# Taps of three convolution chunks as ScalarE products in blocks of four that VectorE adds, GLU banks copied out, and an earlier LayerNorm

## The edit

GLU: ScalarE copies the matmul results of all four chunks out of their banks (two of them did before), and the first two tiles of values and keys wait for these copies. `low(12)` moves ahead of the reciprocal, and the cuts of pieces 13 to 15 stand elsewhere between the GLU steps. Convolution: VectorE does one chunk tap by tap (before: two). ScalarE multiplies the taps of three chunks into blocks of four taps, VectorE adds a block of 128x512 to the first block of the chunk, then the halves and the last two rows. GpSimd adds no taps. LayerNorm: all its steps stand ahead of the first attention step in the lists of VectorE and ScalarE, its two sums stand around the first half of `vals(3)` on TensorE, and `scores(1)` waits for them. The placement of the buffers in memory is left out of the diff.

```diff
...
 LO_DVE = [n for n in range(N_PIECES) if n not in LO_POOL]
-DVE_CT = 2
-PRODS = 12
+DVE_CT = 1
+BLOCK, PRODS = 4, 4
+NBLOCK = -(-TAPS // BLOCK)
...
+        first_0 = place("first_0", [P, BLOCK, NQ], F32, at + 2 * DA * 4)
...
+        graw = place("graw", [P, 4, NAG], F32, at - 2 * PC * 4)
...
-        prod = place("prod", [P, PRODS, NQ], F32, at)
+        prod = place("prod", [P, PRODS, BLOCK, NQ], F32, at - NAG * 4)
...
             a = N_ODD + j // 2 if j % 2 == 0 else j // 2
-            return c, j, cws[:, i:i + 1], u[:, c, a:a + NQ], cvo[:, c, :] if j % 2 else cv[:, c, TS:NTOK]
+            return c, j, cws[:, i:i + 1], u[:, c, a:a + NQ]
+        def first_block(c):
+            return (first_0, first_1)[c % 2]
...
-            taps_done = 0
-            def taps(count):
-                nonlocal taps_done
-                for _ in range(count):
-                    i = taps_done
-                    c, j, w, src, dst = tap_args(DVE_CT * TAPS + i)
-                    if j >= 2:
-                        pool.wait_ge(cp_p, i + 1)
-                        n = (c - DVE_CT) * (TAPS - 2) + j - 2
-                        if j >= 4:
-                            pool.wait_ge(cp_a, n - 1)
-                        pool.tensor_tensor(dst, dst, prod[:, i % PRODS, :], ALU.add).then_inc(cp_a, 1)
-                    if j == TAPS - 1:
-                        pool.wait_ge(cp_a, n + 1)
-                        pool.tensor_tensor(cv[:, c, TS:NTOK], cv[:, c, TS:NTOK], cvo[:, c, :], ALU.add).then_inc(cp_m, 1)
-                    taps_done += 1
...
                 if t < 2:
-                    pe.wait_ge(ag_a, 4)
+                    pe.wait_ge(ag_raw, 8)
                 elif t < 4:
...
                 if t < 2:
-                    pe.wait_ge(ag_a, 3)
+                    pe.wait_ge(ag_raw, 6)
                 elif t < 4:
...
                 if n == 1:
-                    pe.wait_ge(q_m, 2)
+                    pe.wait_ge(ln_v, 1)
+                    pe.wait_ge(ln_xc, 1)
                 pe.wait_ge(d_tt, 2 * n - 1 if n > 1 else 1)
...
             turn_keys(NT - 1)
+            pe.wait_ge(ln_cs, 1)
+            pe.wait_ge(q_m, 2)
+            ln_sums(2, ln_mm)
             vals(3, range(4))
+            pe.wait_ge(ln_cs, 2)
+            ln_sums(3, ln_vv)
             sample_scores()
...
             scores(1)
-            pe.wait_ge(ln_cs, 1)
-            pe.wait_ge(v_ev, 4)
-            ln_sums(7, ln_mm)
             turn_sample_probs()
-            vals(4, range(4))
-            pe.wait_ge(ln_cs, 2)
-            ln_sums(7, ln_vv)
-            vals(4, range(4, KT))
+            vals(4)
             scores(2)
             turn_probs(1)
-            pe.wait_ge(ln_v, 1)
             vals(5)
...
-            for c in range(2):
+            def take_glu(c):
                 for i, t in enumerate((ta, tg)):
+                    dst = t[:, c, :] if c < 2 else graw[:, 2 * (c - 2) + i, :]
                     act.wait_ge(w_used, 2 * c + i + 1)
-                    act.activation(t[:, c, :], bank(2 * c + i, NAG), ACT.Copy).then_inc(ag_raw, 1)
+                    act.activation(dst, bank(2 * c + i, NAG), ACT.Copy).then_inc(ag_raw, 1)
+            take_glu(0)
+            take_glu(1)
             high(8)
...
                 xb_high(k)
-            for n in range(9, 12):
-                high(n)
+            high(9)
+            high(10)
+            take_glu(2)
+            high(11)
+            high(12)
             act.wait_ge(x_ms, 2)
             act.activation(rroot[:], rr[:], ACT.Sqrt).then_inc(x_rt, 1)
+            take_glu(3)
...
             for c in range(CT):
-                high(12 + c)
+                if c == 1:
+                    high(13)
+                    high(14)
+                elif c == 2:
+                    high(15)
                 sigmoid(c)
...
                     i = prods_done
-                    c, j, w, src, dst = tap_args(DVE_CT * TAPS + i)
+                    c, j, w, src = tap_args(DVE_CT * TAPS + i)
+                    b, j_ = divmod(j, BLOCK)
                     if i == 0:
                         act.wait_ge(ag_u, 3 * CT)
-                    if i >= PRODS:
-                        c_, j_ = divmod(i - PRODS, TAPS)
-                        if j_ >= 2:
-                            act.wait_ge(cp_a, c_ * (TAPS - 2) + j_ - 1)
+                    m = (c - DVE_CT) * (NBLOCK - 1) + b - 1
+                    if j_ == 0:
+                        if b == 0 and c >= DVE_CT + 2:
+                            act.wait_ge(cp_m, c - DVE_CT - 1)
+                        elif b and m >= PRODS:
+                            act.wait_ge(cp_a, m - PRODS + 1)
+                    if b == 0:
+                        dst = first_block(c)[:, j_, :]
+                    else:
+                        dst = prod[:, m % PRODS, j_, :]
                     if j == 0:
...
                     else:
-                        act.activation(dst if j == 1 else prod[:, i % PRODS, :], src, ACT.Copy, scale=w).then_inc(cp_p, 1)
+                        act.activation(dst, src, ACT.Copy, scale=w).then_inc(cp_p, 1)
                     prods_done += 1
...
             high(19)
+            prods(4)
             take_values(1)
+            prods(3)
...
                     act.activation(qm[:], qm[:], ACT.Sqrt).then_inc(q_rt, 1)
-                prods(5)
+                prods(9)
...
             prods((CT - DVE_CT) * TAPS)
+            high(20)
+            take_values(2)
             take_keys(NT - 2)
-            high(20)
             take_keys(NT - 1)
-            high(21)
-            take_values(2)
-            exps(0)
-            take_values(3)
-            act.wait_ge(d_tr, 1)
-            act.activation(pT_s[:, 0:512], bank(4), ACT.Copy).then_inc(d_ev, 1)
-            act.activation(pT_s[:, 512:(CKT + 1) * P], bank(5, 3 * P), ACT.Copy).then_inc(d_ev, 1)
-            exps(1)
-            exps(2)
             act.wait_ge(ln_xc, 1)
             act.activation(lsq[:], cv[:], ACT.Square).then_inc(ln_sq, 1)
+            high(21)
             act.wait_ge(ln_v, 1)
             act.activation(lr[:], lr[:], ACT.Sqrt).then_inc(ln_rt, 1)
-            take_values(4)
             act.wait_ge(ln_n, 1)
...
             act.activation(mix[:, 4:KT, 0, :], cv[:], ACT.Copy).then_inc(ln_hi, 1)
+            exps(0)
+            take_values(3)
+            act.wait_ge(d_tr, 1)
+            act.activation(pT_s[:, 0:512], bank(4), ACT.Copy).then_inc(d_ev, 1)
+            act.activation(pT_s[:, 512:(CKT + 1) * P], bank(5, 3 * P), ACT.Copy).then_inc(d_ev, 1)
+            exps(1)
+            exps(2)
+            take_values(4)
             take_probs(1)
...
             dve.tensor_scalar(ekx[0:w4, 5:6], ssx[0:w4, 5:6], RMS_EPS, None, ALU.mult).then_inc(x_ek, 1)
+            low(12)
             dve.wait_ge(x_rt, 1)
...
                 g, a = tg[:, c % 2, :], ta[:, c % 2, :]
+                dve.wait_ge(ag_raw, 2 * c + 2)
                 if c < 2:
-                    dve.wait_ge(ag_raw, 2 * c + 2)
                     g_raw, a_raw = g, a
                 else:
-                    dve.wait_ge(w_used, 2 * c + 2)
                     dve.wait_ge(ag_s, c - 1)
                     dve.wait_ge(ag_u, 3 * (c - 1))
-                    a_raw, g_raw = bank(2 * c, NAG), bank(2 * c + 1, NAG)
+                    a_raw, g_raw = graw[:, 2 * (c - 2), :], graw[:, 2 * (c - 2) + 1, :]
                 dve.tensor_tensor(g, g_raw, rstd[:], ALU.mult).then_inc(ag_g, 1)
...
                 for _ in range(min(count, DVE_CT * TAPS - taps_done)):
-                    c, j, w, src, dst = tap_args(taps_done)
+                    c, j, w, src = tap_args(taps_done)
+                    dst = cvo[:, c, :] if j % 2 else cv[:, c, TS:NTOK]
                     if j == 0:
...
+            blocks_done = 0
+            def add_blocks(count):
+                nonlocal blocks_done
+                for _ in range(count):
+                    i, b = divmod(blocks_done, NBLOCK - 1)
+                    c, b = DVE_CT + i, b + 1
+                    n = min(BLOCK, TAPS - b * BLOCK)
+                    dst = first_block(c)
+                    dve.wait_ge(cp_p, i * TAPS + b * BLOCK + n)
+                    dve.wait_ge(cp_a, blocks_done)
+                    dve.tensor_tensor(dst[:, 0:n], dst[:, 0:n], prod[:, blocks_done % PRODS, 0:n], ALU.add).then_inc(cp_a, 1)
+                    blocks_done += 1
+                    if b == NBLOCK - 1:
+                        dve.wait_ge(cp_a, blocks_done)
+                        dve.tensor_tensor(dst[:, 0:2], dst[:, 0:2], dst[:, 2:4], ALU.add).then_inc(cp_h, 1)
+                        dve.wait_ge(cp_h, i + 1)
+                        dve.tensor_tensor(cv[:, c, TS:NTOK], dst[:, 0], dst[:, 1], ALU.add).then_inc(cp_m, 1)
...
             glu_in(0)
-            glu_in(1)
-            low(12)
-            glu_out(0)
-            glu_in(2)
             low(13)
             low(14)
+            glu_in(1)
+            glu_out(0)
             low(15)
```

(78 more changed lines are left out.)

## The program it belongs to

```python
h = rms_norm(x, attn_norm_g)
q, k, v, a, g = split(h @ w_in)                    # 3 * 512 attention columns, 2 * 512 convolution columns
attn = dilated_window_attention(rms_norm(q), rms_norm(k), v)
u = a * sigmoid(g)                                 # GLU
c = causal_depthwise(u, conv_w) + conv_b           # 31 taps on each of 512 channels
c = silu(layer_norm(c))                            # over the channels
x = x + concat(attn, c) @ w_out
h = rms_norm(x, ffn_norm_g)
x = x + (silu(h @ w_gate) * (h @ w_up)) @ w_down   # 2816 columns
```

## The kernel as it stood

| what | value |
|---|---|
| median of 3 runs | 297.24 us (297.0 to 298.19) |
| the profiled execution: its time, and the span of its slowest core | 300.1 us, 298.3 us |
| spans of the 8 cores | 294.7 to 298.3 us |
| TensorE busy (matmul) | 281.9 us, 95% of the span |
| VectorE, ScalarE, GpSimd busy | 226.5, 196.2, 109.3 us |
| chain of waits that ended last, by engine | TensorE 70%, VectorE 10%, DMA 8% |

### Its profile

How to read it: one execution, slowest core, us unless ns; L and a number is a source line. 1 busy time by engine, 2 the same in 40 slices (tenths; PEclk the granted TensorE clock), 3 DMA queues, 4 the chain that set the end, 5 groups by cost and what they waited for, 6 DMA issues and landing times.

```text
span 298.3 us, 5609 instructions; the slowest of 8 cores (294.7 to 298.3 us)
## 1 busy us (share of the span) xinstructions
PE 281.9 (95%) x2068; PEld 257.3 (86%) x2068; DVE 226.5 (76%) x424; ACT 196.2 (66%) x366; POOL 109.3 (37%) x127
## 2 busy tenths in 40 slices
PE   6798997999999996799999998999999999999996
PEld 6798997788877874577899898999999999999996
DVE  1479799989988558656835969989999998686940
ACT  3676888384777662679854597778788876754600
POOL 0307001052767910003375395555556655200000
PEclk9599999799999998999999999999999999999999
DMA  6999877799991292002599988999999999599410
GB/s 157 302 298 311 271 208 201 217 329 197 154 159 59 80 304 113 0 0 70 218 158 155 270 263 258 263 332 294 292 296 304 305 290 303 139 253 323 193 56 19
DMA packets 22619, 62.73 MB, mean 210 GB/s; under 512 B 4152, under 2 KB 9016, under 8 KB 22464
## 3 DMA queue, kind: packets, MB, share of 16 engines
q1 hardware_dynamic: 22592, 62.38, 74.5%
HBM read 61.13 MB, written 5.44 MB: 223 GB/s over the span
## 4 chain that ended last, share of the span: by engine, by line
PE 70%; DVE 10%; DMA 8%; SPq 5%; ACT 3%; issue 2%; POOL 2%; DVEq 0%
PE ps L479 30%; PE ps L480 11%; DMA raw<-in_w_stream 8%; PE ps L549 7%; PE ps L551 7%; PE ps L550 7%; DVE ring L1044 3%; SPq L338 2%; PE ps L602 2%; PE ps L626 2%; PE ps L659 2%; POOL ring L408 2%; SPq L335 1%; ACT ring L794 1%; DVE cv L1138 1%
## 5 line engine op out<-in xcount | busy, mean ns | idle before, releaser
L1044 DVE TENSOR_TENSOR ring<-raw,ring 128x1024 fp32r<-128x1024 f32 x61 | 76.2, 1259 | 15.5 <-ACT ring L794 15.4
L794 ACT ACTIVATE ring<-raw 128x1024 fp32r<-128x1024 f32 x68 | 70.8, 1051 | 13.9 <-DMA raw<-in_w_stream 13.8
L479 PE MATMUL ps<-h,ring 128*128 128x272 f32 x240 | 58.0, 338 | 1.0 <-DVE gs L1379 1.0
L480 PE MATMUL ps<-h,ring 128*128 128x136 f32 x240 | 54.1, 225 | 0.0
L479 PEld LDWEIGHTS ps<-h,ring 128*128 128x128 f32 x240 | 45.0, 188 | 1.1 <-DVE gs L1379 1.1
L480 PEld LDWEIGHTS ps<-h,ring 128*128 128x128 f32 x240 | 45.8, 191 | 0.0
L408 POOL TENSOR_TENSOR ring<-raw,ring 128x1024 fp32r<-128x1024 f32 x7 | 17.6, 2535 | 50.8 <-ACT ring L794 50.8
L549 PE MATMUL ps<-ring,x 128*128 128x512 f32 (+1 forms) x72 | 29.9, 415 | 1.8 <-DVE ta L1113 1.8
L550 PE MATMUL ps<-ring,x 128*128 128x512 f32 (+1 forms) x72 | 29.0, 403 | 0.0
L551 PE MATMUL ps<-ring,x 128*128 128x512 f32 (+1 forms) x72 | 29.0, 403 | 0.0
L461 POOL TENSOR_TENSOR act<-av,act 128x136 fp32r<-128x136 f32 x22 | 21.9, 997 | 18.3 <-ACT act L1016 18.3
(11 more groups left out here) (201 smaller groups left out, 688.6 us busy)
## 6 DMA issues: line engine op xcount, KB each, us to landing
raw<-in_w_stream SPq DMA_DIRECT2D x94, 512.0 KB, 6.5
out_nk_old<-in_cache_k SPq DMA_DIRECT2D x4, 512.0 KB, 24.9
out_nv_old<-in_cache_v SPq DMA_DIRECT2D x4, 512.0 KB, 27.5
xr<-in_xT SPq DMA_DIRECT2D x4, 418.0 KB, 15.1
ckT<-in_kT_c SPq DMA_DIRECT2D x1, 1536.0 KB, 14.2
cvv<-in_v_c SPq DMA_DIRECT2D x1, 1536.0 KB, 10.8
xr<-in_xT SPq DMA_DIRECT2D x4, 294.0 KB, 7.6
y<-in_xT SPq DMA_DIRECT2D x1, 544.0 KB, 5.6
```

The lines of the kernel that those rows point to most:

```text
L479: pe.matmul(bank(b, N2).rearrange("p (a n) -> p a n", a=2), w_part(n, 0, k), x, start=first, stop=False)
L480: return pe.matmul(bank(b, NTOK), w_part(n, 1, k), x[:, 0], start=False, stop=last)
L794: act.activation(cut_piece(n)[:, 0, :], raw[:, n % RAWS, :], ACT.Copy).then_inc(w_hi, 1)
L1044: dve.tensor_tensor(w[:, 1, :], raw[:, n % RAWS, :], w[:, 0, :].bitcast(F32), ALU.subtract).then_inc(w_lod, 1)
```

## A guess before measuring

TensorE, busy for 95% of the span, sets the end: 7.7 us of waits for 4.6 lose 3.1 us, less 1.7 gained, plus about 0.5 of lowered clock, 1.9 us lost: 299.0 us, range 294.0 to 303.0 us.

## On the chip

The kernel now needs 1.7% more time.

The kernel with the change takes 302.65 us (302.38 to 302.9, 4 runs) against 297.57 us for the kernel before (4 runs): the ratio is 1.017, with a 95% interval from 1.0145 to 1.0195. It is slower by 5.1 us. Some executions, of the kernel before too, take several per cent longer, with two or more cores at a lower mean clock; the ratios leave them out, the medians do not. The profiled execution took 302.57 us, and the span of its slowest core is 300.6 us (cores 299.5 to 300.6 us).

The account below looks back on a forecast made before the run.

Parts of the forecast that it names:

- 7.7 us of new waits: Behind the key tiles: TensorE waits 2.5 us for the channel sum, 2.7 us for the second sum, 2.5 us before the probabilities' turn.
- 0.5 us of lowered clock: TensorE was to lose about 0.5 us to a lowered clock, added to the loss from waits.
- 4.6 us of old waits: TensorE's waits of 2.8 and 1.8 us before the first scores and the LayerNorm sum, to be replaced by new ones.
- The GLU copies gain 1.7 us: First values: the 1.8 us wait for the scaled GLU chunk and half clock go; weight cuts leave 1.7 us gained.
- Products of 0.32 us and adds of 0.6 us: Convolution: ScalarE gets 93 products for 62, 0.32 us each; 21 block adds of about 0.6 us replace 31 VectorE taps.
- The last product ends 6 us after the last key tile, and TensorE waits 2.5 us for the channel sum: Behind the key tiles: channel sum near 107 to 108 us, with TensorE waiting since about 105 us.
- No wait among the key tiles: Key tiles of 6 us each: ScalarE nearly full, but no TensorE wait counted there.
- Waits of 2.7 us for the second sum and of 2.5 us for the first exponentials: LayerNorm: second sum behind subtraction, square, weight cut and reduction, 2.7 us; then 2.5 us before the sample probabilities' turn.
- The tables of Silu and Exp, 1.3 us each: Behind the second sum ScalarE loads both tables, 1.3 us each, before the first exponential.
- The waits of 2.8 and 1.8 us of the old order go: TensorE's waits in front of the first scores and the LayerNorm sum were to go in their old form.

## Afterwards

### Why the prediction was right in its direction and short in its size

The forecast was 299.0 us, slower by 0.6%, with a range from 294.0 to 303.0 us. Measured were 302.65 us, slower by 1.7%. The time lies inside the range by 0.35 us, at its upper end; the loss is nearly three times what was forecast (5.1 us for 1.8).

The step that failed is the stage of the key tiles, from the sums of the queries' squares to the last turned key tile: the forecast counted no wait of TensorE there, and took only ScalarE to be nearly full. One core (core 2) followed in both profiles shows how its sum went. Ahead of the key tiles a gain of 1.7 us was forecast, and 0.9 us came. In the key tiles nothing was forecast, and 3.6 us were lost (46.2 us for 42.6). From there to the second scores a loss of 3.6 us was forecast (7.7 us of new waits and 0.5 us of lowered clock for 4.6 us of old waits), and 2.2 us were lost (23.9 us for 21.7). The direction was right for a reason that was named, the late channel sum ahead of the softmax; the size was short by the term put at nothing.

The main cause of the slower kernel is the order: the LayerNorm now stands ahead of the first softmax steps on VectorE and ScalarE, behind a channel sum that comes late. From the start of the channel sum, with which the LayerNorm begins, to the end of the first exponentials passes a chain of 14.6 us, for which TensorE has too little other work. Of it 2.1 us are a weight piece: the squares end at 112.57 us and their sum starts at 114.69 us, because the cut of a piece stands between them in the list of VectorE. With the LayerNorm alone put back in its old place the kernel took 0.996 of the kernel before, against 1.017 with the change: 2.1%, some 6 us. The stretch from the last turned key tile to the second scores then took 17.6 us in place of 23.9 us. Giving TensorE other work ahead of the sums left the chain at 14.6 us and made the kernel slower still (1.022).

The second part is the division of the taps, which makes the sum late. With the taps alone put back on GpSimd and VectorE the ratio was 1.005, and with the block adds cut to a quarter 0.997. Both bring the sum earlier; the first still lost, so the early LayerNorm costs without the new division too, while the GLU part alone (the copies and the order of the weight cuts around them) made no difference (1.000). Neither part is dear by itself: the early LayerNorm with the old division costs 0.5%, the new division with the late LayerNorm gains 0.4%, and both together cost 1.7%. What costs is a late sum put ahead of the softmax.

Point by point:

- *The GLU copies gain 1.7 us.* This step failed. Alone they gained nothing that could be measured (0.9999, interval 0.9966 to 1.0031). The forecast's rows came from the slowest core of the profile before, the only one with half clock there; the other seven waited 0.5 to 1.7 us at full clock. That core came to the key tiles at 63.9 us, the others at 61.1 to 61.9 us, in an execution of 300.1 us where the median was 297.24 us. And what came earlier was given back in the key tiles, which took 1.4 us longer with the copies alone, with a wait of 1.1 us for the cuts of their weights.
- *Products of 0.32 us and adds of 0.6 us.* Nearly right: 81 products took 25.5 us, 0.31 us each, and a block add 0.69 us:

```profile
L1169 DVE TENSOR_TENSOR first<-first,prod 128x512 f32<-128x512 f32 x18 | 12.4, 689 | 1.7 <-ACT prod L893 0.7
```

The Trainium skill, "VectorE: DVE Perf Modes", section on the TRN2 errata, gives 691 ns for an fp32 sum of two tensors of 512 elements; the trace agrees, with 689 ns.

- *The last product ends 6 us after the last key tile, and TensorE waits 2.5 us for the channel sum.* Both figures were too small. The last key tile was done at 96.9 us and the last product ended at 106.8 us, 10 us later; the wait was 3.9 us. The forecast filled each engine by itself. In the trace they hold each other up: VectorE norms key tile 4 only after four block adds and their joins, and ScalarE squares key tile 5 only at 100.64 us, behind nine products. VectorE was busy for 93% of the stage of the key tiles, before for 83%.
- *No wait among the key tiles.* This is the term that failed. There were two waits, of 0.7 us for a weight cut and of 2.0 us for a normed key tile that stood behind block adds. With the adds cut to a quarter the 2.0 us were gone and the stage shorter by 2.5 us; the rest of its 3.6 us comes with the GLU part, which alone made it 1.4 us longer.
- *Waits of 2.7 us for the second sum and of 2.5 us for the first exponentials, and 0.5 us of lowered clock.* With the 2.5 us for the first sum these terms make 8.2 us, and their total came out, though not its parts. With the LayerNorm put back, TensorE is busy for 15.8 us of this stretch at full clock; over that the change lost 8.1 us. The kernel before lost 5.9 us there and not 4.6 us, for its first wait too was followed by over 3 us at half clock, which the forecast did not count. In the change the clock set no time of its own. After the 3.9 us without work TensorE ran at a mean granted clock of 0.56 for 5.7 us, at its 1.2 GHz level for most of it, and the values that stand there took until VectorE had the second sum ready (115.96 us; TensorE went on at 116.01 us). So the second wait was hidden under the slow values, and at full clock TensorE would have waited instead. On two cores the clock fell inside the stage of the key tiles: that stage took 47.5 us in place of 46.2 us, the waits for the two sums were 2.5 and 0.8 us, and the second scores came after the same 70.0 us from the start of the key tiles. The third wait was 1.4 us.
- *The tables of Silu and Exp, 1.3 us each.* Right in size, 1.28 us each, but only that of Exp lies on the chain: the load for Silu (117.19 to 118.47 us) runs beside the reciprocal and the product on VectorE, for which Silu waits until 119.01 us. The Trainium skill, "ScalarE: Activation LUTs", section "What ACT_TABLE_LOAD costs", has 1283 ns for the load, as here, and besides it a drain of 1380 ns for every switch. Here the load for Exp starts 0.01 us after the last activation ends, and the exponential 0.02 us after the load, so the measurement decides for 1.3 us a switch.
- *The waits of 2.8 and 1.8 us of the old order go.* They did, but the first would have gone without the early LayerNorm too: with the new taps and the old order the first scores no longer waited, and the stretch behind the key tiles fell from 21.7 to 17.6 us (a wait of 1.9 us for the LayerNorm's second sum stayed). What the new taps gained was lost again by the new order.

What stays open: no kernel was run that divides the taps so that the channel sum comes early without filling VectorE, so it isn't shown whether an early LayerNorm can pay at all. Nor was the weight piece moved out of the LayerNorm's chain. The kernels ran on three chips, each beside the kernel before, and ratios of 0.3% to 0.5% stand at the edge of their intervals.

### What to carry to other kernels

Before a long dependent chain is put ahead of the work that feeds the busiest engine, compare when its input is ready and how long the chain is with the work that the busiest engine has left: here 14.6 us of chain met about 8.5 us of values and scores (5.6 us for tile 3, 2.9 us for the scores). VectorE, busy for 93% of the stage of the key tiles, delayed a short step there for which TensorE then waited 2.0 us; so price the queue of a nearly full engine in order, step by step, and not by its sum. Read the rows of a typical core beside those of the slowest before a wait is counted as a gain.

### What the runs showed of the hardware

A wait of TensorE can be followed by half clock, and where that falls decides its price. After the wait of 3.9 us the matmuls of the values took 0.43 us each where they take 0.23 us at full clock; with the wait moved to the scores, eight of them took 2.74 us instead of 1.47 us.

The length of the wait does not tell by itself whether the clock falls. The same wait of 2.0 us among the key tiles was followed by full clock on six cores of the change, and by 3.4 us at half clock on the other two and on all eight cores of the kernel that gives TensorE other work ahead of the sums; the runs do not show what decides. On the two cores of the change this cost nothing, as the next wait was shorter by as much. Behind the last wait, on turns and values that nothing else held up, half clock cost 2.1 us (8.6 us instead of 6.5 us from the turn of the sample's probabilities to the second scores).
